# Delta rule inverse: masked copies into unit matrices and VectorE block transposes, four heads at a time

**Profiler page.** One profiled execution on the slowest core, in us unless ns is written; L12 is line 12 of the kernel. 1 busy time (PEld: TensorE's weight loads), 2 busy tenths in 40 slices (PEclk: granted clock), 3 DMA queues, 4 the chain that ended last, 5 costly groups with the idle time before them and its releaser, 6 DMA issues. The chain is left out here.

```text
span 1134.3 us, 31813 instructions
## 1 busy us (share of the span) xinstructions
PE 944.1 (83%) x13596; PEld 616.0 (54%) x13597; DVE 426.0 (38%) x796; ACT 274.2 (24%) x540; POOL 169.0 (15%) x145
## 2 busy tenths in 40 slices
PE   3599999958789999989965997699898768697755
PEld 1377777635588989975442643345454334354322
DVE  1589924887545564631543111111111101111114
ACT  2221121227512222230321222122222112121212
POOL 0333432250302040000000100000000000000012
PEclk9799999988899999998997998889998889899887
DMA  9735535100610000009156799999999999999955
GB/s 367 273 146 187 187 148 222 57 0 1 81 40 4 4 4 4 4 23 407 56 209 233 268 403 405 408 406 406 407 406 406 406 408 407 407 406 406 407 221 221
DMA packets 79106, 268.32 MB, mean 237 GB/s; under 512 B 13461, under 2 KB 13845, under 8 KB 75701
## 3 DMA queue, kind: packets, MB, share of 16 engines
q1 hardware_dynamic: 71264, 256.86, 58.9%
q0 software_dynamic: 7632, 10.17, 2.7%
q10 hardware_dynamic: 132, 0.13, 0.0%
HBM read 258.93 MB, written 8.14 MB: 235 GB/s over the span
## 5 line engine op out<-in xcount | busy, mean ns | idle before, releaser
L1875 PE MATMUL bank<-upper 128*32 128x256 f32 x2048 | 137.6, 428 | 61.3 <-DMA upper<-in_w_up 58.1
L404 PE MATMUL bank<-parts 128*128 128x512 f32 x672 | 160.1, 398 | 10.9 <-ACT upper L491 10.9
L404 PEld LDWEIGHTS bank<-parts 128*128 128x128 f32 x672 | 127.0, 190 | 44.8 <-ACT upper L491 11.2
L1875 PEld LDWEIGHTS bank<-upper 128*32 128x32 f32 x2048 | 74.5, 123 | 122.3 <-issue 84.9
L1858 PE MATMUL bank<-upper 128*32 128x256 f32 x1504 | 101.1, 387 | 5.8 <-DVE upper L1995 4.6
L1932 POOL DMA_DIRECT2D rows<-upper x45 | 31.3, 696 | 454.2 <-issue 257.8
L366 POOL TENSOR_TENSOR parts<-upper,parts 128x1024 fp32r<-128x1024 f32 x28 | 70.1, 2504 | 144.3 <-DVE parts L560 144.3
L1956 ACT ACTIVATE upper<-bank 128x128 f32<-128x128 f32 x46 | 12.8, 278 | 308.5 <-PE bank L1875 308.5
L985 PE MATMUL bank<-upper 64*64 64x64 f32 x2304 | 77.8, 219 | 3.5 <-ACT upper L1162 2.8
L1875 PE MATMUL bank<-lower,upper 128*32 128x256 f32 x896 | 59.1, 423 | 23.9 <-DMA lower<-in_w_up 18.6
L2006 DVE TENSOR_TENSOR upper<-upper,bank 128x128 f32<-128x128 f32 x46 | 13.2, 288 | 169.8 <-ACT upper L1956 169.8
(11 more groups left out here) (294 smaller groups left out, 1096.9 us busy)
## 6 DMA issues: line engine op xcount, KB each, us to landing
lower<-in_w_down SPq DMA_DIRECT2D x22, 2048.0 KB, 25.1
upper<-in_w_up SPq DMA_DIRECT2D x21, 2048.0 KB, 24.6
upper<-in_w_gate SPq DMA_DIRECT2D x21, 2048.0 KB, 23.8
upper<-in_w_ada SPq DMA_DIRECT2D x12, 2048.0 KB, 11.0
lower<-in_w_gate SPq DMA_DIRECT2D x11, 2048.0 KB, 24.3
lower<-in_w_up SPq DMA_DIRECT2D x11, 2048.0 KB, 24.9
upper<-in_w_down SPq DMA_DIRECT2D x10, 2048.0 KB, 24.7
upper<-in_w_in SPq DMA_DIRECT2D x7, 2048.0 KB, 11.5
```

Of the source, the lines that this page charges most:

```text
L404: mm = pe.matmul(out, left, right[:, c, :], start=(c == 0 and i == 0), stop=(c == KC - 1 and i == 2))
L1875: mm = pe.matmul(psGU[strip, 0:2 * HQ], xT[:, c % (XQ // P), c // (XQ // P), :], gate_up[j][:, :, c, q * HQ:(q + 1) * HQ], start=(c == 0), ...
```

**Timings so far.**

| | before |
|---|---|
| median of 3 runs | 1136.6 us |
| the profiled execution's own time | 1135.89 us |
| span of the profiled execution | 1134.3 us |
| TensorE matmul busy | 944.1 us (83%) |
| VectorE busy | 426.0 us (38%) |
| ScalarE busy | 274.2 us (24%) |
| GpSimd busy | 169.0 us (15%) |
| TensorE's mean granted clock | 0.927 |

**Reference program.**

```python
def gated_delta_rule_chunked(q, k, v, g, beta):
    ...
    m = jnp.where(strict, jnp.einsum("bhnid,bhnjd->bhnij", k_beta, k) * decay, 0.0)
    eye = jnp.eye(DN_CHUNK, dtype=q.dtype)
    t_inv = lax.linalg.triangular_solve(m + eye, jnp.broadcast_to(eye, m.shape), left_side=True,
                                        lower=True, unit_diagonal=True)
    u = jnp.einsum("bhnij,bhnje->bhnie", t_inv, v * beta[..., None])
    w = jnp.einsum("bhnij,bhnjd->bhnid", t_inv, k_beta * jnp.exp(g_cum)[..., None])
    ...
    def step(state, xs):
        q_c, k_c, u_c, w_c, a_c, gl_c = xs
        v_new = u_c - jnp.einsum("bhcd,bhde->bhce", w_c, state)
        o_c = jnp.einsum("bhcd,bhde->bhce", q_c, state) + jnp.einsum("bhij,bhje->bhie", a_c, v_new)
        state = state * jnp.exp(gl_c)[..., None, None] + jnp.einsum("bhcd,bhce->bhde", k_c, v_new)
        return state, o_c
```

**Patch.** For the inverse, each join now has two products in place of three. The product `x` is copied by mask into a buffer that holds unit matrices (`factor[j]`, filled once by GpSimd, one for each join and stream), and this buffer is the left operand of the product that gives the new inverse. The transpose of the inverse, which the next `x` needs, comes from VectorE's `transpose` of 32x32 blocks, read from PSUM, in place of the product `tt`; the first transpose, a product with a unit matrix, goes the same way. ScalarE copies the inverse out of PSUM. Products, masked copies and transposes of the inverse are done for four heads at a time (`QUADS`), with a bank for each four. In TensorE's order the products of step n's state and of step n+1's preparation stand between those of an inverse: one inverse runs at a time, and no longer two. The signs move into `beta`. All engines' loops are written out.

```diff
-    levels, levelst = [], []
+    pairs, levelst = [], []
...
-        levels.append(np.where(half[:, None] == 0, f, g))
-        if 1 <= s < LEVELS - 1:
+        if s == 0:
+            pairs.append(np.where(half[:, None] == 0, f, g))
+        else:
             levelst.append(np.where(half[:, None] == 0, g, f))
-    out["levels"] = np.stack(levels, 1).reshape(P, LEVELS * CH)
-    out["levelst"] = np.stack(levelst, 1).reshape(P, (LEVELS - 2) * CH)
+    out["pairs"] = pairs[0]
+    out["levelst"] = np.stack(levelst, 1).reshape(P, (LEVELS - 1) * CH)
...
-            dve.tensor_scalar(gb, gb, 1.0, None, ALU.add).then_inc(s_gate, 1)
+            dve.tensor_scalar(gb, gb, 1.0, -1.0, ALU.add, ALU.mult).then_inc(s_gate, 1)
...
+QUADS = (range(0, NH // 2), range(NH // 2, NH))
...
+            def units(st, buffers):
+                for b in buffers:
+                    pool.tensor_copy(b, fold.unsqueeze(1).to_broadcast([P, NH, CH])).then_inc(st.s["unit"], 1)
...
-            def invert(st, it, n):
-                s, b = st.s, st.banks
-                if n == 0:
-                    pe.wait_ge(s["u0"], it * 2 + 2)
-                    per_direction(b[2], st.u, unit).then_inc(s["t0"], 1)
-                    return
-                j = (n - 1) // 2
-                if n % 2:
-                    if j == 0:
-                        pe.wait_ge(s["t0out"], it + 1)
-                    else:
-                        pe.wait_ge(s["tjoin"], it * (JOINS - 1) + j)
-                    per_direction(b[0], st.ma[:, :, 1, :], of(st.t)).then_inc(s["x"], 1)
-                    return
-                pe.wait_ge(s["xout"], it * JOINS + j + 1)
+            def product(n, j):
+                st, i, _, _ = of_step(n)
+                for part, heads in enumerate(QUADS):
+                    pe.wait_ge(st.s["turned"], len(QUADS) * (i * JOINS + j) + part + 1)
+                    per_direction(st.banks[(0, 2)[part]], st.ma[:, :, 1, :], of(st.t), heads).then_inc(st.s["x"], 1)
+
+            def update(n, j):
+                st, i, _, _ = of_step(n)
                 if j == 0:
-                    pe.wait_ge(s["qg"], it + 1)
-                else:
-                    pe.wait_ge(s["ujoin"], it * JOINS + j)
-                if j < JOINS - 1:
-                    per_direction(b[2], st.u, of(st.x)).then_inc(s["tt"], 1)
-                per_direction(b[1], st.x, of(st.u)).then_inc(s["uu"], 1)
-
-            def weights(st, it):
-                pe.wait_ge(st.s["ujoin"], it * JOINS + JOINS)
-                pe.wait_ge(st.s["kg"], it * 2 + 2)
+                    pe.wait_ge(st.s["qg"], i + 1)
+                for part, heads in enumerate(QUADS):
+                    if j:
+                        pe.wait_ge(st.s["ujoin"], len(QUADS) * (i * JOINS + j - 1) + part + 1)
+                    pe.wait_ge(st.s["xin"], len(QUADS) * (i * JOINS + j) + part + 1)
+                    per_direction(st.banks[(1, 3)[part]], st.factor[j], of(st.u if j else st.first), heads).then_inc(st.s["uu"], 1)
...
+            decays(0)
+            scores(0)
+            for part in range(3):
+                on_partitions(0, part)
+            for n in range(STEPS):
+                before, after = n >= 1, n + 1 < STEPS
+                product(n, 0)
+                if before:
+                    weights(n - 1)
+                update(n, 0)
+                if before:
+                    queries(n - 1)
+                product(n, 1)
+                if before:
+                    new_values(n - 1)
+                update(n, 1)
+                if before:
+                    increment(n - 1)
+                product(n, 2)
+                if before:
+                    outputs(n - 1)
+                update(n, 2)
+                if after:
+                    decays(n + 1)
+                product(n, 3)
+                if after:
+                    scores(n + 1)
+                update(n, 3)
+                if after:
+                    on_partitions(n + 1, 0)
+                product(n, 4)
+                if after:
+                    on_partitions(n + 1, 1)
+                update(n, 4)
+                if after:
+                    on_partitions(n + 1, 2)
+            weights(STEPS - 1)
+            queries(STEPS - 1)
+            new_values(STEPS - 1)
+            outputs(STEPS - 1)
...
+            def update(n, j):
+                st, i, _, _ = of_step(n)
+                for part, heads in enumerate(QUADS):
+                    c = slice(heads.start * CH, heads.stop * CH)
+                    act.wait_ge(st.s["uu"], len(QUADS) * (i * JOINS + j) + part + 1)
+                    if j < JOINS - 1:
+                        act.wait_ge(st.s["turned"], len(QUADS) * (i * JOINS + j + 1) + part + 1)
+                    act.activation(flat(st.u)[:, c], st.banks[(1, 3)[part]][:, c], ACT.Copy).then_inc(st.s["ujoin"], 1)
...
+            def first_join(n):
+                st, i, _, _ = of_step(n)
+                dve.wait_ge(st.s["ma"], 2 * i + 2)
+                dve.wait_ge(st.s["unit"], 1)
+                dve.sem_inc(s_turn, 1)
+                dve.copy_predicated(st.first, mask(pairs, 0).to_broadcast([P, NH, CH]),
+                                    st.ma[:, :, 1, :]).then_inc(st.s["u0"], 1)
+
+            def first_turn(n):
+                st, i, _, _ = of_step(n)
+                dve.wait_ge(st.s["u0"], i + 1)
+                dve.transpose(flat(st.t), flat(st.first)).then_inc(st.s["turned"], len(QUADS))
+
+            def join(n, j):
+                st, i, _, _ = of_step(n)
+                for part, heads in enumerate(QUADS):
+                    h = slice(heads.start, heads.stop)
+                    dve.wait_ge(st.s["x"], len(QUADS) * (i * JOINS + j) + part + 1)
+                    dve.wait_ge(st.s["unit"], j + 2)
+                    dve.sem_inc(s_turn, 1)
+                    dve.copy_predicated(st.factor[j][:, h, :], mask(levelst, j).to_broadcast([P, len(heads), CH]),
+                                        by_head(st.banks[(0, 2)[part]])[:, h, :]).then_inc(st.s["xin"], 1)
+
+            def turn(n, j):
+                st, i, _, _ = of_step(n)
+                for part, heads in enumerate(QUADS):
+                    c = slice(heads.start * CH, heads.stop * CH)
+                    dve.wait_ge(st.s["uu"], len(QUADS) * (i * JOINS + j - 1) + part + 1)
+                    dve.transpose(flat(st.t)[:, c], st.banks[(1, 3)[part]][:, c]).then_inc(st.s["turned"], 1)
...
-            def join(n, it, j):
-                st = streams[n]
-                s = st.s
-
-                def mask(of, at):
-                    return of[:, at * CH:(at + 1) * CH].bitcast(U32).unsqueeze(1).to_broadcast([P, NH, CH])
-
-                if j < JOINS - 1:
-                    dve.wait_ge(s["tt"], it * (JOINS - 1) + j + 1)
-                    dve.sem_inc(s_turn, 1)
-                    dve.copy_predicated(st.t, mask(levelst, j), by_head(st.banks[2])).then_inc(s["tjoin"], 1)
-                dve.wait_ge(s["uu"], it * JOINS + j + 1)
-                dve.sem_inc(s_turn, 1)
-                dve.copy_predicated(st.u, mask(levels, j + 1), by_head(st.banks[1])).then_inc(s["ujoin"], 1)
...
+            decays(0)
+            scores(0)
+            first_join(0)
+            first_turn(0)
+            keys(0)
+            queries(0)
+            for n in range(STEPS):
+                before, after = n >= 1, n + 1 < STEPS
+                join(n, 0)
+                if before:
+                    scale_state(n - 1)
+                turn(n, 1)
+                join(n, 1)
+                turn(n, 2)
+                if before:
+                    add_state(n - 1)
+                join(n, 2)
+                if before:
+                    outputs(n - 1)
+                turn(n, 3)
+                if after:
+                    decays(n + 1)
+                join(n, 3)
+                if after:
+                    scores(n + 1)
+                turn(n, 4)
+                if after:
+                    first_join(n + 1)
+                join(n, 4)
+                if after:
+                    first_turn(n + 1)
+                    keys(n + 1)
+                    queries(n + 1)
+            outputs(STEPS - 1)
```

More of the change, by code:

```diff
@@ L958, in _, with stage_decays @@
[L958 to L965, removed]
+            def stage_decays(n):
+                st, i, _, _ = of_step(n)
+                wait(pool, st.s["decay"], i)
+                pool.tensor_tensor(st.g, at_step(g_flat, n), cols, ALU.mult).then_inc(st.s["g"], 1)
@@ L968, in _ @@
+            units(streams[1], streams[1].factor)
+            for n in range(2, STEPS):
+                stage_decays(n)
+                stage_tokens(n)
+                stage_betas(n)
             for cc in range(FC):
@@ L993, in unit, with decays, scores @@
                 return ident[rows, d * CH:(d + 1) * CH]
-            def decays(st, it):
-                pe.wait_ge(st.s["g"], it + 1)
-                pe.wait_ge(st.s["newout"], it + START)
```

(153 more changed lines are left out.)

239 lines of the change are left out of this document (92 added, 147 removed).

**Outcome.** New time over old: 0.9662, so faster.

The changed kernel takes 1093.44 us (median of 4 runs, 1092.98 to 1097.94); the kernel before took 1132.72 us beside it (4 runs, 1128.49 to 1137.13). The ratio is 0.9662, 95% interval 0.9606 to 0.9717, so 39 us or 3.4% less.

What follows compares the result with a forecast made beforehand. TensorE's queue bounds delta: 24.5 us a step less 4.65 plus 1 gives 20.8; eight steps save 30 us, the ends cut that to 27, giving 1109 us, 8 times in 10 between 1098 and 1125.

Steps and rivals of the forecast that it cites:

- What bounds the stage: Delta stage: TensorE's queue sets its time, 24.5 us a step, a product of 32 instructions costing 0.93 us.
- What is removed: TensorE in delta: five products fewer a step, the first transpose and four `tt`, 4.65 us, leaving about 19.8 us.
- What is added: VectorE in delta: four half-size transposes of about 0.45 us each half replace five masked copies; 16 us a step.
- The way in which the time would have risen: VectorE's float32 transposes from PSUM cost about 1 us a half, waits exposed: 26 us a step, about 1149 us; slower 0.04.
- The step that failed: Delta: in-order VectorE falls behind while TensorE has only short fillers, adding 1 us a step, so 20.8 us.
- The second term: Delta's ends: first inverse and last state lack work to fill waits, about 4 us net, less the old skewed start.
- the saving reaches the end in full: Behind delta: weight loads start only when the stage ends, so its 27 us saving shortens the whole kernel.
- Its ground: Behind delta: DMA engines are at nine tenths nearly to the end, their weight loads starting when the stage ends.

**Why the prediction was right in its direction and wrong in its size.**

The prediction was 1109 us, between 1098 and 1125, faster by a 27 us shorter stage. The kernel took 1093.44 us, below that range.

What bounds the stage: TensorE's queue, said the prediction, with a product of 32 matmuls at 0.93 us. That was right. Between two steps of the changed kernel TensorE is busy 39.36 of 39.99 us, and when five products a step were added outside the inverse's chain, with nothing else changed, a step went from 19.87 to 24.4 us, the stage from 174.3 to 212.4 us and the kernel to 1134.8 us (one run). The kernel before had 212.4 us too.

What is removed: five products a step, 4.65 us. Right: a step went from 24.51 to 19.87 us, 4.64 us less.

What is added: about 0.45 us was estimated for a half's transpose from PSUM; it took 0.44 us. VectorE was put at 16 us a step and took 14.5 us. The prediction's list of VectorE's work was incomplete: of a step's joins nine whole masked copies go (five of the inverse, four of its transpose), and ten masked copies and eight transposes of four heads and one whole transpose come. The way in which the time would have risen, a transpose at twice a copy's cost, did not happen.

The step that failed: "I add 1 us a step for that, so 20.8 us". This was for VectorE, which works in order and has decays, scores, first join, transpose, keys and queries to do while TensorE has only short products. The measured term is nothing, since a step took 19.87 us where TensorE's work had been put at about 19.8 us: TensorE waits (39.99 - 39.36) / 2 = 0.3 us a step, less than the 0.65 us that it waited before ((49.04 - 47.73) / 2) and that stood in the 19.8 us already. The wait that was feared exists at that place, but it is 0.22 us (before the product at 378.06 us that waits for a masked copy behind the decays). After it VectorE's masked copies are ready just before or while the products run that read them. A product of four heads can start after the first half's 0.44 us while the second half is copied, and where VectorE comes late, at 384.04 us, a product of the previous step's state runs meanwhile.

Over eight steps that mis-sized term is 37.1 - 29.6 = 7.5 us. The second term was the ends, put at 2.6 us of loss (29.6 us of gain cut to 27). They brought 1.0 us of gain: 212.4 - 8 x 24.51 = 16.3 us before, 174.3 - 8 x 19.87 = 15.3 us after. Together that is the 11 us by which the stage came out shorter than forecast. The forecast missed the time by 15.6 us. Of the other 4.5 us, 3.9 us are in the starting point: the prediction went from 1136.6 us, and with another run the kernel before has a median of 1132.72 us.

That the saving reaches the end in full was right in its outcome. From the end of the stage to the end of the kernel it was 627.2 us before and 624.1 us after. Its ground was read too favourably: behind the stage the DMA engines are at nine tenths for one slice of 28 us, then at one to seven tenths for four, and only then at nine nearly to the end.

What the prediction did not see is how much of the gain hangs on the rest of the change. It took the products as the gain, and the order and the halves as a risk to it. With the block transposes alone in the kernel before (ten products an inverse, two inverses at a time in the old order, all eight heads in one copy), the kernel took 1140.05 us, 1.0092 of before. A join took 4.68 us or more from product to product and TensorE waited 10.8 us in two steps, more than the products had saved. With the old order put back and all else kept, two steps took 44.4 us and the stage 183.3 us. With eight heads at a time in the new order it was 43.3 us and 197.7 us, and with both undone 48.9 us and 199.9 us. With neither undone it was 39.7 us and 174.3 us. So with both undone the two steps take as long as the 49.0 us before the change, and what is left of the gain is 12.5 us of 212.4 us, nearly all of it ahead of the first product of new values.

So the main cause of the measured 39 us is that TensorE, which sets the stage's time, has five products fewer a step, 4.6 us each step and 37 us over eight, and that its queue stays full without them. The second half is not given by the first: it takes the order, in which the state's and the next step's products stand between those of one inverse, and the halves, which shorten the wait from a product to the copy that reads it.

The Trainium skill's page "VectorE: DVE Perf Modes", section "The three transpose paths", says that VectorE transposes only within blocks of 32x32. That is enough here, since the transposed inverse is needed only up to blocks of 32; no row of the profile shows the blocks themselves. The Trainium skill's page "Vector Engine (DVE) Microarchitecture Reference", section "3.8 The reshape front-end and per-opcode configuration", says that the transpose is pipelined at one element a cycle in each lane. The trace goes with it as far as it can be seen without the cycle: the time grows with the columns as a masked copy's does. From PSUM 256 columns took 0.44 us and 512 columns 0.72 us, and masked copies of these sizes 0.44 and 0.73 us.

What stays open: how much of the old order's loss is its own. With the old order put back, VectorE's keys and queries did not stand where the kernel before had them, and the granted clock was 0.96 in place of 1.00. So the 4.7 us in two steps for the order need not be its price: TensorE was busy 40.2 us for the same products in place of 39.4 us, and the rest are waits. Nor was the short join (masked copy into unit matrices, the transpose read from PSUM beside ScalarE's copy) tried apart from the halves in a pure form. The nearest pair, all eight heads at a time in the old order, is 50.8 against 48.9 us in two steps and 217.2 against 199.9 us in the stage. These two differ in one thing more: the change also writes the loops of ScalarE and VectorE out, and no run tried that alone.

**What to carry to other kernels.**

When work leaves an engine that is the bound, add up the chain that the remaining work has to go through, and compare it with what the engine now has to do in that time. Where the chain is longer, the saved work comes back as waits (here all of it, 50.8 us for two steps where it had been 49.0). A chain of small dependent products over several engines is hidden by other work put between its links in the engine's order, and shortened by passing each link on in halves. In the middle of this stage the two nearly add up (9.2 us of two steps' 48.9 us), but at its ends, where there is nothing to put between, the halves are what helps. When a run is to tell whether an engine's queue is full, double some of its work that nothing waits for: if the time rises by the whole of it, as here by 0.91 of 0.93 us, it is.

**What the runs showed of the hardware.**

The granted clock of TensorE fell to its lower level inside the stage after waits of 0.8 to 2 us between single products. In the changed kernel with copies, transposes and products of the inverse over eight heads at a time, the same product of 32 matmuls took 1.15 us at first in the last inverse, and then 1.72, 1.97 and 1.98 us, with waits of 1.06, 0.81 and 1.06 us before them. From 475.5 to 480.5 us, over the last two, the granted clock is 0.50, which is 1.2 of 2.4 GHz. In the old order with four heads at a time, a stretch that holds most of a wait of 1.97 us and the one behind it show it:

```profile
core 0: us, PE busy (x) PEld busy (x) DVE busy (x) ACT busy (x) POOL busy (x), PEclk, DMA share, GB/s
397.00:399.00 2.00, 0.70 (x13) 0.73 (x15) 1.89 (x6) 0.00 (x0) 2.00 (x3) 0.82 0.00 0
399.00:401.00 2.00, 1.60 (x30) 1.42 (x29) 1.95 (x5) 0.29 (x1) 1.92 (x2) 0.50 0.04 8
```

Not every row of such waits brings it down. With the block transposes alone in the kernel before, TensorE waited 0.2 to 1.8 us between many of its products, 10.8 us in two steps, and the granted clock was 1.00 in both pairs of steps read.

The Trainium skill's page "TensorE: Matmul & The Clock Gate", section "Part 1: The HAM clock gate (the "warmup" mystery)", says that a gate halves the array's clock by how busy it has been; the trace agrees as far as the two levels go, with 0.50 and 1.00 for the granted clock.

A wait in a chain of products can thus cost more than itself. In the kernel with eight heads at a time the last inverse, with nothing between its products, ran partly at half clock, and the stage's ends took about 9 us more than with halves. How much of this is the clock and how much the waits was not separated.
